# A decoder block on one core: compressed keys on a block diagonal, and all compressed probabilities turned at once

## What was changed

The compressed keys of both groups are put on a block diagonal (128 x 30, zero elsewhere), so that one product of full height gives the scores of a head of each group. The probabilities of all heads are kept in fields of 32 columns, zero beyond the 15 keys. A new item, `cmp_turn`, ahead of the first head's turn, turns them with four transposes of 128x128 (one for each group and half of the tokens), and ScalarE copies them out of PT0 in two copies. Head by head, the narrow transpose and its two copies go. The compressed values are computed four times, at rows 0, 32, 64 and 96, so that each pair's output product finds them at the rows of its field. The first head's turn fills PT1 first and then waits for the copy out of PT0. The mask tiles lose their head axis.

```diff
+        if i == 4:
+            sched.append(("cmp_turn",))
         if 0 <= i - 4 < NH:
             sched.append(("head_turn", i - 4))
...
-        Pc = view("f", TT * NH * NCMP).rearrange("p (s h n) -> p s h n", s=TT, h=NH)
+        Pc_all = view("f", TT * NH * 32).rearrange("p (s h n) -> p s h n", s=TT, h=NH)
+        Pc = Pc_all[:, :, :, 0:NCMP]
+        PcT = [view("f", T), ntok[:, 1, 768:1024]]
...
+            link(pool.memset(Pc_all, 0.0))
...
                 for g in range(2):
-                    last = mm(PT[0][0:NCMP, 128 + DH * g:128 + DH * (g + 1)], hid[:, 1, g * NCMP:(g + 1) * NCMP],
-                              cw2[:, 1, :], start=True, stop=True)
+                    for q in range(4):
+                        last = mm(PT[0][32 * q:32 * q + NCMP, 128 + DH * g:128 + DH * (g + 1)],
+                                  hid[:, 1, g * NCMP:(g + 1) * NCMP], cw2[:, 1, :], start=True, stop=True,
+                                  tile_position=(0, 32 * q), skip_group_check=True)
...
                 for s in range(TT):
-                    for r, g in ((r, g) for r in range(NR) for g in range(2)):
-                        o = (s * NR + r) * NCMP
-                        last = mm((OB[0], SC[0])[g][:, o:o + NCMP], qT[64 * g:64 * g + 64, r, s * P:(s + 1) * P],
-                                  kcT[64 * g:64 * g + 64, g * NCMP:(g + 1) * NCMP], start=True, stop=True,
+                    for r in range(NR):
+                        o = (s * NR + r) * NG
+                        last = mm(OB[0][:, o:o + NG], qT[:, r, s * P:(s + 1) * P], kcT, start=True, stop=True,
                                   skip_group_check=True)
...
+            def cmp_turn():
+
+                pe.wait_ge(cmp_p, 1)
+                for g in range(2):
+                    for s in range(TT):
+                        last = tr(PT[0][:, (2 * g + s) * P:(2 * g + s + 1) * P],
+                                  Pc_all[:, s, NR * g:NR * (g + 1), :].rearrange("p h n -> p (h n)"), ident[:, :])
+                last.then_inc(pt_done, 1)
+
             def head_turn(n_):
-                h = head_of(n_)
                 pe.wait_ge(probs_done, n_ + 1)
-                if n_ == 0:
-                    pe.wait_ge(cmp_p, 1)
-                else:
-                    pe.wait_ge(pt_copied[0], n_)
+                if n_:
+                    pe.wait_ge(pt_copied[0], n_ + 1)
                     pe.wait_ge(pt_copied[1], n_)
-                for b in range(2):
+                for b in ((0, 1) if n_ else (1, 0)):
+                    if n_ == 0 and b == 0:
+                        pe.wait_ge(pt_copied[0], 1)
                     for n, (s_, t_) in enumerate(((0, 0), (0, 1), (1, 1))):
-                        tr(PT[b][:, n * P:(n + 1) * P], Pb[:, n_ % 2, t_, b, s_ * P:(s_ + 1) * P], ident[:, :])
-                    last = tr(PT[b][0:NCMP, 384:512], Pc[:, b, h, :], ident[:, :])
+                        last = tr(PT[b][:, n * P:(n + 1) * P], Pb[:, n_ % 2, t_, b, s_ * P:(s_ + 1) * P], ident[:, :])
                 last.then_inc(pt_done, 1)
...
-                both(slice(0, T), [PcT[half][0:NCMP, :] for half in range(2)], [vc[0:NCMP, g, :] for g in range(2)],
-                     start=False, stop=True).then_inc(o_done, 1)
+                mine = slice(32 * j, 32 * j + NCMP)
+                both(slice(0, T), [PcT[half][mine, :] for half in range(2)], [vc[mine, g, :] for g in range(2)],
+                     row=32 * j, start=False, stop=True).then_inc(o_done, 1)
...
+                elif kind == "cmp_turn":
+                    act.wait_ge(pt_done, 1)
+                    for g in range(2):
+                        last = A(PcT[g], PT[0][:, g * T:(g + 1) * T], ACT.Copy)
+                    last.then_inc(pt_copied[0], 1)
                 elif kind == "head_turn":
                     h = item[1]
-                    act.wait_ge(pt_done, h + 1)
-                    A(PTb[h % 2][:, 0, :], PT[0][:, 0:384], ACT.Copy)
-                    A(PcT[h % 2][0:NCMP, 0:P], PT[0][0:NCMP, 384:512], ACT.Copy).then_inc(pt_copied[0], 1)
+                    act.wait_ge(pt_done, h + 2)
+                    A(PTb[h % 2][:, 0, :], PT[0][:, 0:384], ACT.Copy).then_inc(pt_copied[0], 1)
...
                     dve.wait_ge(cmp_kv, 1)
-                    cp(kcT, PT[0][:, 64:64 + NG])
-                    cp(vc[0:NCMP, :, :], PT[0][0:NCMP, 128:256].rearrange("p (g e) -> p g e", g=2)).then_inc(cmp_kv_sb, 1)
+                    for g in range(2):
+                        mine, keys = slice(64 * g, 64 * g + 64), slice(g * NCMP, (g + 1) * NCMP)
+                        ins = cp(kcT[mine, keys], PT[0][mine, 64 + g * NCMP:64 + (g + 1) * NCMP])
+                    ins.then_inc(cmp_kv_sb, 1)
+                    for q in range(4):
+                        mine = slice(32 * q, 32 * q + NCMP)
+                        cp(vc[mine, :, :], PT[0][mine, 128:256].rearrange("p (g e) -> p g e", g=2))
...
-                    dve.wait_ge(pt_done, h + 1)
-                    cp(PTb[h % 2][:, 1, :], PT[1][:, 0:384])
-                    cp(PcT[h % 2][0:NCMP, P:2 * P], PT[1][0:NCMP, 384:512]).then_inc(pt_copied[1], 1)
+                    dve.wait_ge(pt_done, h + 2)
+                    cp(PTb[h % 2][:, 1, :], PT[1][:, 0:384]).then_inc(pt_copied[1], 1)
```

More of the change, by code:

```diff
@@ L180, in hybrid_block @@
             "p (v i n) -> p v i n", v=2, i=LT)
-        turned_even = view("f", 1024)
+        turned_even = view("f", 768)
         MPT = view("f", 384)
-        Pc = view("f", TT * NH * NCMP).rearrange("p (s h n) -> p s h n", s=TT, h=NH)
+        Pc_all = view("f", TT * NH * 32).rearrange("p (s h n) -> p s h n", s=TT, h=NH)
+        Pc = Pc_all[:, :, :, 0:NCMP]
+        PcT = [view("f", T), ntok[:, 1, 768:1024]]
         Zc = view("f", TT * NH * NCMP).rearrange("p (s h n) -> p s h n", s=TT, h=NH)
-        cneg = view("f", TT * NH * NCMP).rearrange("p (s h n) -> p s h n", s=TT, h=NH)
-        c01 = view("f", TT * NH * NCMP).rearrange("p (s h n) -> p s h n", s=TT, h=NH)
+        cneg = view("f", TT * NCMP).rearrange("p (s n) -> p s n", s=TT)
+        c01 = view("f", TT * NCMP).rearrange("p (s n) -> p s n", s=TT)
         oT = view("f", 4 * T).rearrange("p (j t) -> p j t", j=4)
@@ L217, in hybrid_block @@
         PTb = [v[:, 0:768].rearrange("p (b t) -> p b t", b=2) for v in turned]
-        PcT = [v[:, 768:1024] for v in turned]
         mtmp = Pb[:, 0].rearrange("p s b t -> p (s b t)")[:, 0:512]
@@ L706, in _ @@
                     step(pool.affine_select(out=m[:, s], in_=m[:, s], compare_op=ALU.is_ge, fill=f,
-                                       base=s * P - (CLEN - 1), pattern=[[0, NH], [-STRIDE, NCMP]],
+                                       base=s * P - (CLEN - 1), pattern=[[-STRIDE, NCMP]],
                                        channel_multiplier=1), masks)
@@ L991, in heads_out @@
                 pe.wait_ge(exp_done, min(2 * j + 4, NH))
-                pe.wait_ge(pt_copied[0], 2 * j + 2)
+                pe.wait_ge(pt_copied[0], 2 * j + 3)
                 pe.wait_ge(pt_copied[1], 2 * j + 2)
@@ L995, in heads_out, with both @@
                     pe.wait_ge(o_copied, j)
-                def both(cols, value, weights, **flags):
+                def both(cols, value, weights, row=0, **flags):
                     for half in range(2):
                         last = mm(OB[0][64 * half:64 * half + 64, cols], weights[half], value[half],
-                                  tile_position=(0, 64 * half), skip_group_check=True, **flags)
+                                  tile_position=(row, 64 * half), skip_group_check=True, **flags)
                     return last
@@ L1211, in _ @@
                     pair_scores(item[1])
+                elif kind == "cmp_turn":
+                    cmp_turn()
                 elif kind == "head_turn":
@@ L1550, in _ @@
                         if n_ >= 2:
-                            act.wait_ge(pt_done, n_ - 1)
+                            act.wait_ge(pt_done, n_)
                         for s in range(TT):
@@ L1664, in _ @@
                     link(dve.memset(grow[:, 7, :], 0.0))
+                    dve.memset(kcT, 0.0)
                     dve.tensor_reduce(fold[:], ident.rearrange("p (g m) -> p m g", g=4), AX, ALU.add).then_inc(params_done, 1)
@@ L1812, in _ @@
                     dve.wait_ge(cmp_kv, 1)
-                    cp(kcT, PT[0][:, 64:64 + NG])
-                    cp(vc[0:NCMP, :, :], PT[0][0:NCMP, 128:256].rearrange("p (g e) -> p g e", g=2)).then_inc(cmp_kv_sb, 1)
+                    for g in range(2):
[5 more added lines that the diff above has]
+                        cp(vc[mine, :, :], PT[0][mine, 128:256].rearrange("p (g e) -> p g e", g=2))
                 elif kind == "cmp_scores":
                     dve.wait_ge(cmp_score, 1)
-                    for g in range(2):
-                        sc_ = (OB[0], SC[0])[g][:, 0:TT * NR * NCMP].rearrange("p (s h n) -> p s h n", s=TT, h=NR)
```

(8 more changed lines are left out.)

## The computation

```python
kc = nsa_compress(k_cmp, pe_k, w1_k, w2_k)          # (group, 15 keys, 64)
vc = nsa_compress(v_cmp, pe_v, w1_v, w2_v)
cmp_mask = (jnp.arange(nc) * CMP_STRIDE + CMP_LEN - 1)[None, :] <= tpos[:, None]
s_c = jnp.einsum('bgrsd,bgnd->bgrsn', qh, kc).astype(f32) * scale
p_c = jax.nn.softmax(jnp.where(cmp_mask, s_c, NEG_INF), axis=-1) * cmp_mask
o_cmp = jnp.einsum('bgrsn,bgnd->bgrsd', p_c.astype(vc.dtype), vc)
...
o = g[0] * o_cmp + g[1] * o_sel + g[2] * o_win
...
h = h + (1.0 + gt1) * mix
h = h + (1.0 + gt2) * moe_ffn(n, ...)
```

## Where the time went without the edit

| | |
|---|---|
| time, median of 3 runs | 1266.61 us (1263.81 to 1269.16) |
| profiled execution, its own time | 1265.43 us |
| profiled execution, span | 1263.7 us |
| TensorE busy | 1054.7 us, 83% |
| VectorE busy | 347.2 us, 27% |
| ScalarE busy | 201.1 us, 16% |
| GpSimd busy | 87.5 us, 7% |
| DMA | 464.12 MB, mean 367 GB/s |
| chain that ended last | TensorE 49%, DMA 27%, SyncE's queue 18% |

### Its profile

How to read it: one execution, slowest core, us unless ns; L and a number is a source line. 1 busy time by engine, 2 the same in 40 slices (tenths; PEclk the granted TensorE clock), 3 DMA queues, 4 the chain that set the end, 5 groups by cost and what they waited for, 6 DMA issues and landing times.

```text
span 1263.7 us, 19180 instructions
## 1 busy us (share of the span) xinstructions
PE 1054.7 (83%) x6079; PEld 466.5 (37%) x6080; DVE 347.2 (27%) x768; ACT 201.1 (16%) x346; POOL 87.5 (7%) x109
## 2 busy tenths in 40 slices
PE   5999999997999999999887878787887666666677
PEld 2988877743433232323232323222222111121122
DVE  2155521425232332323222222222222222222223
ACT  2035643102010111101100000000000001011012
POOL 3003846010000000000000000000000000000000
PEclk8999999998999999999898889898889888888889
DMA  9992768539799899989999999999999999999997
GB/s 366 279 374 93 269 225 257 210 107 411 303 415 418 354 418 371 418 350 417 418 418 417 418 418 417 418 416 418 417 418 417 417 417 417 416 418 416 418 417 287
DMA packets 108088, 464.12 MB, mean 367 GB/s; under 512 B 15696, under 2 KB 35284, under 8 KB 72224
## 3 DMA queue, kind: packets, MB, share of 16 engines
q1 hardware_dynamic: 107432, 462.49, 92.2%
q0 software_dynamic: 576, 1.26, 0.3%
q10 hardware_dynamic: 56, 0.03, 0.0%
HBM read 462.71 MB, written 1.05 MB: 367 GB/s over the span
## 4 chain that ended last, share of the span: by engine, by line
PE 49%; DMA 27%; SPq 18%; issue 3%; DVE 3%; ACT 1%; DVEq 0%; ACTq 0%
DMA stage<-in_exp_w_dram 25%; SPq L554 16%; PE SC L1277 11%; PE PJ L781 9%; PE PJ L1353 6%; PE PJ L1247 4%; PE PJ L787 2%; PE PT L1292 2%; PE SC L1286 2%; PE PJ L1061 2%; DMA stage<-in_ada_w_dram 2%; PE OB L1292 1%; PE PJ L1257 1%; PE OB L1084 1%; PE PJ L1094 1%
## 5 line engine op out<-in xcount | busy, mean ns | idle before, releaser
L1277 PE MATMUL SC<-stage 128*32 128x512 f32 (+1 forms) x1936 | 310.9, 641 | 172.8 <-DMA stage<-in_exp_w_dram 148.9
L1277 PEld LDWEIGHTS SC<-stage 128*32 128x32 f32 (+1 forms) x1936 | 93.1, 122 | 371.4 <-issue 201.7
L1353 PE MATMUL PJ<-stage 128*32 128x512 f32 (+1 forms) x1120 | 169.0, 595 | 0.2 <-DMA stage<-in_exp_w_dram 0.2
L2045 DVE TENSOR_SCALAR stage<-SC 128x512 f32<-128x512 f32 x35 | 24.2, 692 | 444.5 <-PE SC L1277 444.5
L1609 ACT ACTIVATE stage<-stage 128x512 f32<-128x512 f32 x35 | 22.0, 630 | 681.1 <-DVE stage L2045 681.1
L781 PE MATMUL PJ<-nT,stage 128*128 128x256 f32 x512 | 113.6, 380 | 0.5 <-DVE nT L1712 0.5
L781 PEld LDWEIGHTS PJ<-nT,stage 128*128 128x128 f32 x512 | 96.1, 190 | 14.5 <-issue 1.4
L1247 PE MATMUL PJ<-ntok,stage 128*64 128x512 f32 x288 | 94.7, 789 | 1.2 <-DVE stage L1943 1.2
L1353 PEld LDWEIGHTS PJ<-stage 128*32 128x32 f32 (+1 forms) x1120 | 48.0, 119 | 119.0 <-issue 117.9
L730 POOL TENSOR_TENSOR stage<-stage 128x512 f32<-128x512 f32 x56 | 70.3, 1286 | 122.0 <-ACT stage L1456 121.5
L1997 DVE TENSOR_SCALAR stage<-stage 128x64 f32 x70 | 14.6, 251 | 158.9 <-issue 158.9
(11 more groups left out here) (373 smaller groups left out, 843.4 us busy)
## 6 DMA issues: line engine op xcount, KB each, us to landing
stage<-in_exp_w_dram SPq DMA_DIRECT2D x352, 1024.0 KB, 19.8
stage<-in_ada_w_dram SPq DMA_DIRECT2D x24, 1024.0 KB, 10.7
stage<-in_w_in_dram SPq DMA_DIRECT2D x19, 1024.0 KB, 10.7
nT<-in_exp_w_dram SPq DMA_DIRECT2D x16, 1024.0 KB, 18.1
early<-in_exp_w_dram SPq DMA_DIRECT2D x16, 1024.0 KB, 19.0
stage<-in_w_out_dram SPq DMA_DIRECT2D x4, 1024.0 KB, 6.1
stage<-in_w_in_dram SPq DMA_DIRECT2D x8, 256.0 KB, 5.0
stage<-in_w_up_nsa_dram SPq DMA_DIRECT2D x2, 1024.0 KB, 10.5
```

The source lines that it names most:

```text
L1277: last = mm(out_, lhs[:, 0:n], quarter(rows, q), tile_position=(0, col), skip_group_check=True, **flags)
L1353: last = mm(XB[r0:r0 + n, :], lhs, weights(ch, (k % 2) * D + half * HD, (k % 2) * D + (half + 1) * HD), start=first, stop=final, tile_posi ...
```

## Forecast, written ahead of the run

The prediction took TensorE to bound the attention stage, with the expert stream starting only after it. It summed +2.6 (wait) + 0.5 (value products) - 1.5 (narrow turns) = +1.6 us to 1268.2 us, between 1264 and 1272.

## Measured

The kernel needs nearly the same time, 0.29% more.

| | before | after |
|---|---|---|
| time, median of 20 runs each | 1265.91 us (1261.67 to 1269.16) | 1269.87 us (1265.59 to 1272.33) |
| ratio | | 1.0029, 95% interval 1.0018 to 1.0041 |
| profiled execution, its own time | 1265.43 us | 1265.59 us |
| profiled execution, span | 1263.7 us | 1263.8 us |

The changed kernel is slower by 3.7 us (the ratio's 0.29% of 1265.91; 2.3 to 5.2 us by the interval; the two medians differ by 4.0 us), within half a per cent. The prediction said 1268.2 us in 1264 to 1272 and gave "within half a per cent" 0.92. So the two spans differ by 0.1 us only, and the loss has to be looked for stage by stage.

A forecast was written before the change was run, and what follows sets the result against it.

The forecast's parts named there:

- TensorE sets the pace here, and what it loses lasts: Attention stage, 120 to 150 us: TensorE busy throughout; what it gains or loses should reach the end nearly one to one.
- The saving: Turns behind the first head: 14 narrow ones no longer done, at 0.11 us of TensorE each, give 1.5 us.
- The compressed scores: Score products, 92.55 to 94.44 us: save nothing; 16 pairs already ran side by side, 16 full-height passes keep the step.
- the six more products for the values: Compressed values on TensorE: some 12 more passes on different column fields, put at 0.5 us, 1.3 us at most.
- The small copies: The 16 small copies that go with the narrow turns: said to be off the path.
- The new wait: First head's turn: TensorE waits for ScalarE to empty bank 0; +2.6 us, the head's own two narrow turns counted in.
- The order on ScalarE: ScalarE at the first head's turn: 2.04 us scaling from 111.51, projection evacuated at 113.66, two copies from 113.93 to about 114.7.
- Late loads: Weight ring: later copies push the scalings that free its slots, so loads arrive late; 1274 us; slower given chance 0.05.

## Review

### Why the prediction was right in its outcome and short in its sum

The main cause that the trace shows is a new wait: behind the first head's turn into PT1, TensorE stands still for 2.57 us until ScalarE has copied the turn of all compressed probabilities out of PT0, and it then works at half its clock for some 3 us. The two cost 3.85 us by the second head's turn (119.57 us before, 123.42 after). The narrow turns that are gone give 1.53 us back over the seven other heads, which leaves 2.32 us at the start of the last wide projection (214.43 against 216.75). That is the low end of the measured 3.7 us (2.3 to 5.2). It is read from one execution of each kernel; no run took the wait away.

Point by point:

- **TensorE sets the pace here, and what it loses lasts.** Held through the mixer: the 2.32 us at 216.75 is still 2.32 at the next step of the chain, 224.56. That it lasts through the expert stage is borne out by the medians only. In that stage, up to 594 us, a fall of the clock moved a single execution by 1.7 us (one block of 64 products took 8.77 us before and 7.07 after). Behind 594 us the weight loads set the pace: the loads that start at about 654 and 1197 us lie 542.74 us apart before and 542.72 after.
- **The saving was said to be 1.5 us, 14 narrow turns at 0.11 us.** The lateness shrank from 3.85 to 2.32 us, by 1.53; in the chain of waits a head's turn that does not follow an output takes 0.66 us, for 0.87 before. This was right.
- **The compressed scores were said to save nothing, the six more products for the values to cost 0.5 us.** The scores stayed a step of 1.80 us (92.60 to 94.40), for 1.89 before. The value products went from 4 instructions to 16 and from 0.40 to 0.42 us, as the four column fields ran side by side, so 0.5 us was too much; projection 3 even began 0.04 us earlier. The Trainium skill, in "TensorE: Matmul & The Clock Gate", section "Part 3: Packing small matmuls — row/col tiling", says that products placed on distinct parts of the array run at the same time. The trace agrees: twelve more instructions took 0.02 us more.
- **The small copies were taken to be off the path.** The saving of 1.53 us is accounted for by TensorE's 14 narrow turns alone, which leaves nothing for the copies. A rival reading is that the block diagonal costs the time: VectorE now makes six copies of keys and values for two, and its last product of the compressed probabilities ends at 102.3 us for 100.8 before. But VectorE's next step that counts, the maxima of the first pair of heads, began at 107.02 us for 107.07 before. The lateness had gone before anybody waited for it.
- **The new wait was put at 2.6 us.** The trace has 2.57 us of idle time. The order on ScalarE was as forecast: a scaling of 2.04 us from 111.45, the copies of the projection, then its own two, the last from 114.13 and done at 114.58, for 114.7 in the prediction. The wide turns were done shortly after 110.9 us, and their copies began 3 us later because ScalarE had older work. "TensorE: Matmul & The Clock Gate" of the Trainium skill, in the table at its head, calls ScalarE's queue strictly first in, first out. The trace agrees: the copies began at 113.87, behind all that stands before them in the program.
- **The step that failed is the clock, which the sum left out.** The prediction took the work behind the wait at the full clock. The granted clock fell from 1.00 to 0.50 at about 114.0 us, within the standstill, and was 0.50 until some 117.4. In that time the three turns took 0.90 us, for 0.55 behind a wait at the full clock, and the projection was on the chain for 7.88 us for 6.91: 0.35 + 0.97 = 1.3 us. The projection started 2.87 us late, so the wait itself is 2.87 - 0.35 = 2.5 us of the lateness. With the clock in and the 0.5 us of the value products out, the predicted sum is 2.6 + 1.3 - 1.5 = 2.4 us, against 2.32 in the trace. "TensorE: Matmul & The Clock Gate" of the Trainium skill, section "Part 1: The HAM clock gate (the "warmup" mystery)", has the array run at either 1.2 or 2.4 GHz and ties the lower level to a lack of activity. The trace agrees with both levels: in stretches of one microsecond it has 0.50 and 1.00, and 0.81 and 0.98 only where a stretch holds the switch. That the fall came in a standstill agrees as well, but not every standstill brought one (below).
- **Late loads were the prediction's strongest way to a slower kernel.** The later copies would push ScalarE's scalings, and with them the slots of the weight ring; 1274 us was given for it, without a sum. The queue that issues the loads did wait longer for GpSimd's sums of the scaled weights between 90 and 300 us, 89.5 us in total for 85.3 before. But TensorE waited for no load there in either trace, so it cost nothing in the mixer.

The outcome was thus forecast with part of the reason missing. The sum gave 1.6 us, a ratio of 1.0013, and the measured interval begins at 1.0018; the range of 1264 to 1272 us was wide enough to hold that. That 1268.2 us is only 1.7 us from the measured 1269.87 is partly luck: the 1.6 us were added to 1266.61 us, the median of three runs of the kernel before, and 20 runs put that at 1265.91.

Why did the profiled executions show 0.1 us and not 3.7? The lateness can be followed. At 222 us it was 2.3 us. It rose to 3.4 us where the first long load of expert weights had landed (395.74 before, 399.15 after). A fall of the clock makes little of this rise: at 304 to 308 us the clock was 1.00 before and 0.50 after, and the lateness is 2.39 us behind it. It is 2.66 us at 336 us and 2.80 at 371, and the last 0.6 us came while the chain followed the load, 24.18 us before and 24.80 after; why is open. It fell to 1.7 us by the block of products at 412.52 (414.24 after), as the clock in 390 to 400 us was 0.85 before and 1.00 after. It fell from 1.74 to 0.05 us at 510, where the 64 products took 8.77 us before and 7.07 after, at a clock of 0.83 and 1.00. Each of these two falls cost the execution of before 1.7 us, and the changed kernel's had neither. Without them the two would differ by 0.1 + 3.4 = 3.5 us, by an estimate from these numbers, close to the measured 3.7. Falls of this size can make up a good part of the 7 us by which runs of either kernel differ; that is an inference from two traces.

The length of a standstill alone does not tell whether the clock falls. In the execution of before, TensorE stood for 2.38 us ahead of 395.74 and for 2.18 us ahead of 495.21, and each time the clock was 0.50 about 1 us after it had work again. At the same two places of the other execution it stood for 3.20 and 2.17 us, and the clock stayed at 1.00.

What stays open: whether the fall behind the new wait comes in every run (without it the mixer stage would lose 1.0 us), and whether the 1.4 us between 2.3 and the middle of the interval is more than scatter. One candidate is the 1.1 us that came up between 222 and 399 us, from the clock and the weight loads meeting a shifted schedule. No run here tells it.

### What to carry to other kernels

Work bundled to save many small steps gets one consumer that waits for all of it: look at what the evacuating engine does at that moment, in its own order. Here a 2.04 us scaling and a projection's copies stood in front of two copies, while the same engine had been idle for more than 3 us earlier on, from 102.19 to 105.75. Where the bound engine is TensorE, price a standstill with and without a fall of the clock behind it: 2.5 us of waiting took 1.3 us more with it here, while standstills of 2.17 and 3.20 us elsewhere were followed by no fall. And where single executions scatter by more than the change, follow the lateness through the chain and take the outcome from the medians.

### What was not expected of the hardware

- TensorE stood idle for 0.58 us, worked for 0.55 us and stood for 2.57 us, and the granted clock went to 0.50 before it had work again. The 1.01 us of idle time at the same place before the change left the clock at 1.00.
- Standstills of nearly one length had different sequels: 2.18 us was followed by a clock of 0.50, 2.17 us at the same place of the other execution was not, and neither was one of 3.20 us.
- Sixteen matmul instructions of 64 columns on four column fields took 0.42 us, four without the fields 0.40 us.
- A single fall of the clock in the expert stage (one block of 64 products 8.77 us for 7.07) comes to 1.7 us, where the change costs 2.32 us in the mixer stage, and two of them hid it in the profiled spans, which agree to 0.1 us.
